# The chunk form of the S5 input: a round trip through DRAM in place of two rounds of TensorE turns

**Profile.** One profiled execution on the slowest core, in us unless ns is written; L12 is line 12 of the kernel. 1 busy time (PEld: TensorE's weight loads), 2 busy tenths in 40 slices (PEclk: granted clock), 3 DMA queues, 4 the chain that ended last, 5 costly groups with the idle time before them and its releaser, 6 DMA issues.

```text
span 957.9 us, 14252 instructions
## 1 busy us (share of the span) xinstructions
PE 883.4 (92%) x5616; PEld 479.2 (50%) x5616; DVE 423.7 (44%) x1107; ACT 195.3 (20%) x426; POOL 7.7 (1%) x7
## 2 busy tenths in 40 slices
PE   1779999999998999999989999899899899989984
PEld 1435768655675555466544354255245236336432
DVE  4599896897022143256243232232233232232237
ACT  4124325101223100251120221110211211211212
POOL 0000000000000000000000000000000000000003
PEclk9779999999998999999999999999999999999998
DMA  9995136120416703012999999999999999999991
GB/s 261 396 370 222 50 129 221 45 88 1 157 56 270 288 1 132 0 67 119 423 421 416 425 427 426 426 426 426 427 426 426 415 425 426 426 426 419 388 415 73
DMA packets 50087, 272.50 MB, mean 284 GB/s; under 512 B 5729, under 2 KB 14343, under 8 KB 21535
## 3 DMA queue, kind: packets, MB, share of 16 engines
q1 hardware_dynamic: 48706, 267.31, 68.5%
q10 hardware_dynamic: 1312, 4.25, 1.4%
HBM read 268.30 MB, written 3.24 MB: 283 GB/s over the span
## 4 chain that ended last, share of the span: by engine, by line
PE 56%; DMA 8%; ACT 2%; DVE 2%; issue 1%; SPq 1%; DVEq 0%
PE bank L1576 17%; PE bank L1615 8%; PE bank L1552 7%; PE bank L1597 6%; DMA sb<-w 4%; PE bank L1443 4%; DMA sb_W<-w 3%; PE bank L1429 3%; PE bank L1412 2%; PE bank L1466 2%; PE bank L1500 1%; PE bank L1433 1%; DVE sb L1961 1%; SPq L1132 1%; PE bank L1460 1%
## 5 line engine op out<-in xcount | busy, mean ns | idle before, releaser
L1576 PE MATMUL bank<-sb 128*32 128x512 f32 (+2 forms) x1312 | 190.4, 611 | 12.1 <-DMA sb<-w 6.4
L1576 PEld LDWEIGHTS bank<-sb 128*32 128x32 f32 (+2 forms) x1312 | 56.3, 116 | 111.9 <-issue 111.0
L1597 PE MATMUL bank<-sb 128*32 128x512 f32 (+2 forms) x552 | 87.4, 596 | 4.7 <-ACT sb L1719 4.7
L1552 PE MATMUL bank<-sb_Y,sb_ST 128*128 128x512 f32 x312 | 83.1, 415 | 5.4 <-DVE sb L2148 2.4
L719 PE MATMUL bank<-early 128*128 128x384 f32 x256 | 82.8, 486 | 0.0
L1961 DVE TENSOR_TENSOR sb<-sb,bank 128x512 f32<-128x512 f32 x78 | 53.6, 688 | 62.3 <-PE bank L1552 61.2
L1615 PE MATMUL bank<-sb_S,sb_H 128*128 128x512 f32 (+1 forms) x336 | 74.3, 380 | 0.9 <-DVE sb L1961 0.9
L1552 PEld LDWEIGHTS bank<-sb_Y,sb_ST 128*128 128x128 f32 x312 | 54.3, 190 | 39.7 <-DVE sb L1961 13.9
L1615 PEld LDWEIGHTS bank<-sb_S,sb_H 128*128 128x128 f32 x336 | 59.2, 188 | 18.2 <-issue 6.0
L2065 DVE TENSOR_TENSOR sb_Y<-bank,sb_Y 128x512 fp32r<-128x512 f32 x52 | 36.0, 692 | 67.8 <-ACT sb_Y L1724 67.8
L719 PEld LDWEIGHTS bank<-early 128*128 128x128 f32 x256 | 48.6, 190 | 33.9 <-issue 0.2
(11 more groups left out here) (293 smaller groups left out, 1033.1 us busy)
## 6 DMA issues: line engine op xcount, KB each, us to landing
sb<-w SPq DMA_DIRECT2D x161, 1024.0 KB, 17.6
sb_W<-w SPq DMA_DIRECT2D x31, 1024.0 KB, 19.6
sb<-w_ada SPq DMA_DIRECT2D x15, 1024.0 KB, 7.9
early<-w_in SPq DMA_DIRECT2D x12, 1024.0 KB, 11.1
early<-w_ada SPq DMA_DIRECT2D x9, 1024.0 KB, 24.9
sb<-w_out SPq DMA_DIRECT2D x1, 4096.0 KB, 18.0
sb<-ada_dram SPq DMA_DIRECT2D x6, 512.0 KB, 15.5
early<-w_proj_s SPq DMA_DIRECT2D x1, 2560.0 KB, 15.8
```

The costliest lines, as they stand in the source:

```text
L1552: ins = nc.tensor.matmul(bank[m % 2][:, :], ST[:, p, j * P:(j + 1) * P], YR[:, x, p % 2, 512 * h:512 * h + 512], start=p == ps[0] and x == ...
L1576: ins = nc.tensor.matmul(bank[2 + p % 2][c0:c0 + w, :], XT[:, c, P * p + c0:P * p + c0 + w], gate_up_weights(units)[:, :, c, :], start=c = ...
L1597: ins = nc.tensor.matmul(bank[y_bank[p][h]][c0:c0 + w, :], hidT[:, f, c0:c0 + w], down_weights(units)[:, f, 512 * h:512 * h + 512], start= ...
```

**Timings so far.**

| what | value |
|---|---|
| time, median of 3 runs | 965.37 us (960.45 to 965.87) |
| the profiled execution's own time, and its span | 959.69 us, 957.9 us |
| TensorE busy | 883.4 us, 92% of the span |
| VectorE busy | 423.7 us, 44% |
| ScalarE busy | 195.3 us, 20% |
| DMA, mean | 284 GB/s, 272.50 MB in 50087 packets (5729 under 512 B) |
| TensorE in 110 to 130 us, 130 to 150 us | busy 20.00 and 19.84 of 20.00 us |

**Reference program.**

```python
h = rms_norm(x) * (1 + scale1) + shift1
u = (h @ w_in)[..., :768]                      # 384 tokens x 48 groups x 16 channels
ug = u.reshape(B, L, 48, 16)
bu_r = einsum("gph,blgh->blgp", bbr[d], ug)    # for both directions d, and bu_i alike
h_r, h_i = associative_scan(...)               # states over the tokens
y = d_skip * u + einsum("ghp,blgp->blgh", c_re[d], h_r) - einsum(... c_im[d], h_i)
```

**Modification.** Each block of `u` is copied out of PSUM with the tokens reordered (position in the chunk outermost) and stored to a DRAM scratch tensor. Eight reads for each block, one per position in the chunk, bring it back into 16 partitions each, as 16 x 8 runs of 48 floats (192 bytes). The stores and reads are issued by ScalarE's queue, and a store waits until the one before it has landed. Both rounds of turns, their PSUM copies and the buffer `Uc` are gone; TensorE's sums wait for the reads instead.

```diff
+        u_dram = nc.dram_tensor("u_dram", [FT, P, TOK], F32).ap()
-        Uc = at(o_T, 2048, slice(0, NC)).rearrange("p (b n) -> p b n", b=2)
...
                 def u_rows(f):
                     act.wait_ge(u_mm, f + 1)
-                    nc.scalar.activation(uT[:, f, :], mid_bank("u", f)[:, 0:TOK], ACT.Copy).then_inc(u_ok, 1)
-
-                def chunk_rows(f):
-                    for half in range(2):
-                        act.wait_ge(uc_T, 2 * f + half + 1)
-                        nc.scalar.activation(*uc_copy(f, half), ACT.Copy).then_inc(uc_ok, 1)
-
-                def chunk_cols(f):
-                    act.wait_ge(u2_T, f + 1)
-                    nc.scalar.activation(U[:, 8 * f:8 * f + 8, :].rearrange("p g k -> p (g k)"), bank[5 + f % 2][:, 0:8 * NC],
-                                         ACT.Copy).then_inc(u2_ok, 1)
+                    nc.scalar.activation(uT[:, f, :].rearrange("p (s k) -> p s k", s=LC),
+                                         mid_bank("u", f)[:, 0:TOK].rearrange("p (k s) -> p s k", s=LC), ACT.Copy).then_inc(u_ok, 1)
+                    act.wait_ge(u_ok, f + 1)
+                    if f:
+                        act.wait_ge(u_out, 16 * f)
+                    act.dma_start(u_dram[f], uT[:, f, :]).then_inc(u_out, 16)
+
+                def chunk_form(f):
+                    act.wait_ge(u_out, 16 * (f + 1))
+                    src = u_dram[f].rearrange("(g h) (s k) -> s h g k", g=8, s=LC)
+                    for s in range(LC):
+                        act.dma_start(U[GH * s:GH * s + GH, 8 * f:8 * f + 8, :], src[s]).then_inc(u_in, 16)
...
                 u_rows(0)
                 u_rows(1)
-                chunk_rows(0)
+                chunk_form(0)
                 u_rows(2)
-                chunk_cols(0)
-                chunk_rows(1)
-                chunk_cols(1)
-                chunk_rows(2)
-                chunk_cols(2)
+                chunk_form(1)
                 act.wait_ge(ada_out, 64)
+                chunk_form(2)
                 ada_rows(1)
...
                 u_rows(3)
                 u_rows(4)
-                chunk_rows(3)
+                chunk_form(3)
                 u_rows(5)
-                chunk_cols(3)
-                chunk_rows(4)
-                chunk_cols(4)
-                chunk_rows(5)
-                chunk_cols(5)
+                chunk_form(4)
+                chunk_form(5)
                 ada_rows(2)
...
-                def by_chunk(f):
-                    ...
-                    for half in range(2):
-                        for k in range(4):
-                            ins = nc.tensor.transpose(bank[1 + half][0:NC, k * P:(k + 1) * P], uT[:, f, 4 * half + k:TOK:LC], ident)
-                        ins.then_inc(uc_T, 1)
-
-                def turned(f):
-                    ...
-                    for k in range(8):
-                        ins = nc.tensor.transpose(bank[5 + f % 2][:, k * NC:(k + 1) * NC], Uc[:, f % 2, P * k:P * k + P], ident[0:NC, 0:NC])
-                    ins.then_inc(u2_T, 1)
...
                 def table(n):
-                    if n % (NG // 2) == 0:
-                        pe.wait_ge(uc_ok, 6 if n == 0 else 2 * FT)
...
                 def sums(n):
                     if n % (NG // 2) == 0:
-                        pe.wait_ge(u2_ok, 3 if n == 0 else FT)
+                        pe.wait_ge(u_in, 16 * LC * (3 if n == 0 else FT))
...
                 u_chunk(1)
-                by_chunk(0)
                 ada(1, 3)
                 ada(1, 4)
                 u_chunk(2)
-                turned(0)
-                by_chunk(1)
                 ada(1, 5)
                 ada(1, 6)
-                turned(1)
-                by_chunk(2)
                 ada(1, 7)
                 ada(1, 8)
-                turned(2)
                 unit_groups(0, NG // 2)
...
```

More of the change, by code:

```diff
@@ L257, in build @@
             "u_mm", "u_ok", "z_mm", "z_ok", "kk_mm", "kk_act", "kk_ok", "zero_ok")]
-        uc_T, uc_ok, u2_T, u2_ok, bt_T, bt_ok, v_mm, v_ok, scan_ok, fin_ok, fin_T, fin_row, dram_out = [sem(n) for n in (
-            "uc_T", "uc_ok", "u2_T", "u2_ok", "bt_T", "bt_ok", "v_mm", "v_ok", "scan_ok", "fin_ok", "fin_T", "fin_row", "dram_out")]
+        u_out, u_in, bt_T, bt_ok, v_mm, v_ok, scan_ok, fin_ok, fin_T, fin_row, dram_out = [sem(n) for n in (
+            "u_out", "u_in", "bt_T", "bt_ok", "v_mm", "v_ok", "scan_ok", "fin_ok", "fin_T", "fin_row", "dram_out")]
         gl_mm, gl_ok, t_T, t_ok, srev_ok, y_mm, y_ok = [sem(n) for n in (
@@ L306, in mid_bank @@
             return bank[3 + MID.index((kind, n)) % 2]
-        def uc_copy(f, half):
-            dst = Uc[:, f % 2].rearrange("p (g s h) -> p s g h", g=8, h=GH)[:, 4 * half:4 * half + 4]
-            return dst, bank[1 + half][0:NC, :].rearrange("p (s g h) -> p s g h", s=4, h=GH)
         def src_cond(name):
@@ L749, in _ @@
                 u_chunk(4)
-                by_chunk(3)
                 ada(2, 3)
@@ L753, in _ @@
                 u_chunk(5)
-                turned(3)
-                by_chunk(4)
                 ada(2, 5)
                 ada(2, 6)
-                turned(4)
-                by_chunk(5)
                 ada(2, 7)
                 ada(2, 8)
-                turned(5)
                 for j in range(NT):
```

**Forecast.** TensorE was taken to bound the kernel where the change acts. From 965.4 us, 5.3 us was taken off for the second half and 0 counted for the first, giving 960 us, range 953 to 973.

**Outcome.** Change in run time: +0.53%.

The changed kernel took 969.25 us (median; 965.78 to 971.64) against 964.7 us: a ratio of 1.0053, 95% interval 1.0033 to 1.0074, about 5 us slower. The profiled execution took 965.78 us with a span of 964.0 us.

What follows compares the result with a forecast made beforehand.

Steps and rivals of the forecast that it cites:

- The work removed: On TensorE, both rounds of turns go: 6.4 + 4.2 = 10.6 us, 5.3 us in each half.
- The price of an issue: On ScalarE: four issues took 1.15 us, so eight take about 2.3 us; last read for blocks 0 to 2 out near 82 us.
- the first half: Blocks 0 to 2: first sums start between 3 us earlier and 2 us later; gain counted as 0.
- The weights beside the reads: Before the first sums: the last read lands beside weight loads, between 85 and 90 us, an estimate.
- The second half: Blocks 3 to 5: z rows, 10.6 us, and some adaLN products hide a store and its reads; full 5.3 us saved.
- The bound by VectorE: Before the first sums: ScalarE's tables wait for VectorE's last first-level step, ending at 84.15 us; at most about 3 us gained.
- The way to the other side: 192-byte packets drain slowly beside weights; sums start about 100 us, second half saves nothing: about 976 us; over 1% slower 0.20.

**Why the prediction was wrong.**

The forecast was 960 us, 0.5% faster. The kernel became 0.5% slower: 969.25 against 964.7 us, a ratio of 1.0053 (1.0033 to 1.0074).

**The main cause.** The reads that bring the chunk form of blocks 0 to 2 back from DRAM were issued while the weights of the last third of the adaLN product streamed through the same DMA engines: their issues took longer, and they landed late. TensorE stopped for 13.7 us and began its first sums at 94.0 us, not 88.0. With these weights alone held back until the reads had landed, the sums began at 88.1 us and the kernel took 0.9998 (0.9983 to 1.0014) of the time before: the loss was gone. The reads' median from issue to landing was 10.3 us beside the weights and 1.9 us without. From 84 to 88 us the weights took 97.8% of the DMA engines' time, and 203 packets of the reads moved for 205 of the weights; in the next 4 us, as the weights ran out, 1704 moved. The Trainium skill (DMA: Bandwidth & Descriptors, Queues, rings and completion order) says that each DMA engine goes round its queues and serves one whole packet of each at a time; the two counts of these 4 us agree (in the 4 us before they were 360 and 214), and by that rule a queue of 192-byte packets gets a tiny share of the bytes beside packets of about 7 KB (0.03 MB beside 1.52 MB).

**The work removed** was sized rightly: both rounds of turns, 10.6 us of TensorE, are gone.

**The price of an issue** was the step that failed first. The forecast took it from four small stores, 1.15 us, so 2.3 us for eight reads, and had the last read of the first half out near 82 us. The sixteen reads of blocks 1 and 2 took ScalarE 11.38 us beside the weights, and the last of them was out at 87.9 us. With idle DMA engines the like sixteen of blocks 4 and 5 took 7.7 us: a read of 128 short runs costs ScalarE about 0.48 us there and not 0.29. ScalarE's first table copy stands behind these issues; it began at 90.1 us and takes 0.6, so the sums could not have begun before 90.7 us, however soon the reads landed. The landing accounts for the rest, to 94.0.

**The weights beside the reads** were given too little. The forecast named them for the landing, which it put 3 to 8 us behind the last issue, between 85 and 90 us, and counted zero for the first half. That distance came out right: TensorE was released 6.1 us behind the last issue. But that the weights would also slow the issues was put at nothing, and so all of it came 6 us later, with TensorE's start at 94.0 us. Between the start of u's second block and that of its fourth the kernel lost 6.7 us. The traffic was at hand, as SyncE loads the next weights as soon as TensorE frees their buffers, which is when the reads are issued.

**The second half** was counted as a full gain of 5.3 us since the z rows (the products for the remaining columns of `w_in`) and adaLN products would hide the reads. They did hide the landing: the sums there waited for no read. But the copies of the adaLN rows, a wait until these rows are stored, and the copies of the z rows stand behind the sixteen issues in ScalarE's program, and TensorE needs the first z copy before it can write the third z product. It stopped for 1.9 us, the granted clock was 0.61 in the 4 us behind that, the z rows took 12.6 us in place of 10.6, and 1.1 us of gain was left. The low clock does not always follow: with the weights held back, and with the change in the second half alone, a stop of like length (2.2 and 1.9 us) left the clock at 1.00 and the z rows at 10.9 us, and the half gained 2.4 and 2.8 us. With these reads issued by SyncE the stop and the low clock were gone and the half took 4.9 us less than before. Timed beside the changed kernel, the kernel with these reads on SyncE took 3.5 us less (1.0035 against 1.0076 of the time before); an earlier measurement of it gave 1.0070 (1.0045 to 1.0096) and does not show that gain.

**The bound by VectorE** was right: the forecast said that ScalarE's tables wait for VectorE's last first-level step, so that at most 3 us could be had in the first half. With all reads issued by SyncE, ahead of the weights, ScalarE waited 2.93 us for exactly that step, TensorE later waited 2.32 us for VectorE again, and the first half was no shorter than before (46.4 against 45.3 us). The kernel took 0.9981 (0.9964 to 0.9998) of the time before: even without either cost the change is worth some 2 us of its 10.6.

**The way to the other side** that the forecast gave, short packets that drain slowly beside the weights, was the one that came, in a milder form: the sums began at 94 rather than 100 us, and the time rose by 0.5%, not by the more than 1% that had a chance of 0.20. The kernel with the weights held back shows which part of it counts: with the DMA engines otherwise idle the same packets landed in 1.9 us.

**What to carry to other kernels.**

Before work is moved to DMA, look at what else is in the queues at that moment, and what releases it: loads that the same engine's progress sets free arrive just when the new transfers do, and a queue of short packets beside a stream of long ones lands late. Price each issue on the engine that makes it, at the load that the queues then have, and follow that engine's program to the next instruction that somebody waits for. Then ask which engine is next in line: here VectorE left the first half no shorter even when neither weights nor issues stood in the way.

**What the runs showed of the hardware that was not expected.**

With nothing beside them, reads of 128 runs of 192 bytes landed in 1.9 us (median) after the issue; beside 1 MB loads the same reads took 10.3 us in the stretch before the first sums, and 4.7 and 4.6 us in two others, of eight reads each (from 69 and from 129 us on). An issue also takes longer when the engines are full: sixteen took 11.38 us in place of 7.7, all on ScalarE. And a stop can cost more than its length: with TensorE idle from 80.3 to 94.0 us the granted clock was 0.50 from 84 to 96 us, the lower of its two levels (1.2 and 2.4 GHz), and the first sums took 1.09 us in place of the 0.67 of later ones. Stops of 1.9 to 2.2 us among the z rows were followed by 0.61 and 0.70 in two traces and by 1.00 in two others.
